# Routing of a two-layer MoE model: router on transposed residual rows, one-hot rows straight from the ranks

### Which function is being tuned?

```python
def rmsnorm(x, w):
    y = x * lax.rsqrt(jnp.mean(x * x, axis=-1, keepdims=True) + EPS)
    return y * w

def moe_swiglu(h, router_w, wg, wu, wd):
    logits = jnp.einsum('bsd,de->bse', h, router_w).astype(jnp.float32)
    top_val, top_idx = lax.top_k(logits, TOP_K)
    gates = jax.nn.softmax(top_val, axis=-1)
    combine = jnp.sum(jax.nn.one_hot(top_idx, N_EXPERTS) * gates[..., None], axis=-2)
    out = jnp.zeros_like(h)
    for e in range(N_EXPERTS):
        out = out + combine[..., e:e + 1] * swiglu(h, wg[e], wu[e], wd[e])
    return out

# layer 1
x = x + hybrid_mixer(rmsnorm(x, norm1_w[1]), ...)
h = rmsnorm(x, norm2_w[1])
x = x + moe_swiglu(h, moe_router, moe_w_gate, moe_w_up, moe_w_down)
```

### What does the change do?

The router no longer reads the normalised rows. It reads transposes of the residual rows `x`, with the norm's weight multiplied into the router's weights (`rww`, made in the second mixer from a transposed parameter tile that is eight columns wider). The factor 1/rms of a row is left out of the logits, and is multiplied into the difference of the two best logits before its exponential. Block 0 is transposed and half of the router's matmuls are put between the last matmuls of the output projection. The last split of the mixer's part (`wout_split(1, 5)`, a sub-tile of the first expert) moves behind. The one-hot rows of the first pair are built in two wide operations straight from `rank_gate`, ahead of the item count, the gates and that split. The five matmuls of the ranks stay as they are, between the two fillers. The loop's count is read at the loop's entrance on each engine.

```diff
+                if l > 0:
+                    dve.wait_ge(rw_in, 16)
+                    V.tensor_tensor(rww[:], rw[:], bc(prm[:, PRM_2:PRM_ALL].unsqueeze(2), [P, KD, E]), ALU.mult)\
+                        .then_inc(rww_ready, 1)
...
@@ ScalarE @@
+            def route():
+                sqrt_table()
+                norm_block(3, 0, x_mixed, 3)
+                for q in range(2):
+                    act.wait_ge(h2T_psum, q + 1)
+                    nc.scalar.activation(block_view(h2T, q), block_psum(q), ACT.Copy).then_inc(h2T_ready, 1)
+                act.wait_ge(h_ready, 7)
+                nc.scalar.activation(h_hi[:, 0, :], hm[:, 0, :], ACT.Copy).then_inc(h_hi_ready, 1)
+                wout_split(1, 5)
+                norm_block(3, 1, x_mixed, 4)
+                act.wait_ge(h_ready, 8)
+                nc.scalar.activation(h_hi[:, 1, :], hm[:, 1, :], ACT.Copy).then_inc(h_hi_ready, 1)
+                act.wait_ge(gate_diff, 1)
+                nc.scalar.activation(sm(6, 2), sm(6, 2), ACT.Exp).then_inc(gate_exp, 1)
...
@@ VectorE, route() @@
+                norm_block(3, 0)
+                dve.wait_ge(split_used, MIX_BASE[1] + 17)
+                add_mixed(1, 0)
+                low_rows(0)
+                dve.wait_ge(split_used, MIX_BASE[1] + 18)
+                add_mixed(1, 1).then_inc(x_mixed, 1)
+                for q in range(2, 4):
+                    dve.wait_ge(h2T_psum, q + 1)
+                    V.tensor_copy(block_view(h2T, q), block_psum(q)).then_inc(h2T1_ready, 1)
+                norm_block(3, 1)
                 dve.wait_ge(logits, 1)
...
                 V.tensor_tensor(lg, oh1, oh2, ALU.add).then_inc(sel_ready, 1)
+                chain(V.tensor_tensor(sm(6, 2), sm(10, 2), sm(8, 2), ALU.subtract))
+                V.tensor_tensor(sm(6, 2), sm(6, 2), sm(1)[:, 2:4], ALU.mult).then_inc(gate_diff, 1)
+                low_rows(1)
+
+                dve.wait_ge(sel_ready, 1)
+                dve.wait_ge(ranks, 1)
+                chain(V.tensor_tensor(t2, ps[:, 2, 0:16].rearrange("p (b e) -> p b e", b=NB), lg, ALU.mult))
+                for half in range(2):
+                    ins = V.tensor_scalar(rank_gate[:, 0, :, 1 + E * half:1 + E * half + E], t2, -1.0 - P * half, None,
+                                          ALU.add)
+                chain(ins)
+                for b in range(NB):
+                    ins = V.tensor_tensor(sel[:, b], iota.unsqueeze(1).to_broadcast([P, 3, P]),
+                                          bc(rank_gate[:, 0, b, 0:3].unsqueeze(2), [P, 3, P]), ALU.is_equal)
+                ins.then_inc(sel_built, 1)
...
+                wout_split(1, 5)
...
@@ TensorE, end of mixer(1) @@
-                    w_out(1, 1, (1,))
-                    keep_warm(6, 13)
+                    transposed_x(0)
+                    w_out(1, 1, (1,), range(2))
+                    pe.wait_ge(rww_ready, 1)
+                    pe.wait_ge(h2T_ready, 1)
+                    router(0, 0)
+                    w_out(1, 1, (1,), range(2, 4))
+                    pe.wait_ge(h2T_ready, 2)
+                    router(0, 1)
+                    transposed_x(1)
...
-            transposed_norm(3, 0, h2T_psum)
-            keep_warm(6, 4)
...
+            for h in range(2):
+                pe.wait_ge(h2T1_ready, h + 1)
+                ins = router(1, h)
             ins.then_inc(logits, 1)
-            keep_warm(6, 12)
+            keep_warm(1, 12)
             pe.wait_ge(sel_ready, 1)
...
-            keep_warm(0, 12)
-            pe.wait_ge(routed, 1)
-            last = pe.value_load(n_items[0:1, 1:2], min_val=E // 2 - 1, max_val=E - 1)
-            moe(last)
+            keep_warm(1, 5)
+            moe()
...
@@ moe() of TensorE, and in the same way of ScalarE and VectorE @@
+                pe.wait_ge(routed, 1)
+                last = pe.value_load(n_items[0:1, 1:2], min_val=E // 2 - 1, max_val=E - 1)
                 with pe.Fori(0, last) as p:
```

More of the change, by code:

```diff
@@ L65 @@
 PRM_B, PRM_N = TAPS * XT, TAPS * XT + XT
+PRM_2, PRM_ALL = PRM, PRM + KD
 C_ID, C_IOTA, C_LE, C_GE, C_ONE, C_ROT = (P * i for i in range(6))
@@ L131, in hybrid_kernel @@
         bqk = sb("bqk", [P, 4, T])
-        prm_rows = sb("prm_rows", [PRM, LAYERS, P])
-        prm = sb("prm", [P, PRM])
+        prm_rows = sb("prm_rows", [PRM_ALL, LAYERS, P])
+        prm = sb("prm", [P, PRM_ALL])
         heads8 = sb("heads8", [P, LAYERS, 3, SH])
@@ L136, in hybrid_kernel @@
         rw = sb("rw", [P, KD, E])
+        rww = sb("rww", [P, KD, E])
         rank_gate = sb("rank_gate", [P, 2, NB, NI])
@@ L218, in hybrid_kernel @@
         dense_n0 = sem("dense_n0")
+        rww_ready, h2T1_ready = sem("rww_ready"), sem("h2T1_ready")
         dt_in = [sem(f"dt_in{half}") for half in range(2)]
@@ L384, in _ @@
                 pool.dma_start(rows[PRM_N + 2:PRM], ssd_norm_d[l].rearrange("(m c) -> m c", c=P)).then_inc(prm_in, 16)
+                pool.dma_start(rows[PRM_2:PRM_ALL], norm2_d[l].rearrange("(k c) -> k c", c=P)).then_inc(prm_in, 16)
                 for i, src in enumerate((dt_bias_d, a_log_d, d_skip_d)):
@@ L480, in mixer @@
                 act.wait_ge(prm_psum, l + 1)
-                nc.scalar.activation(prm[:], ps[:, 4, 0:PRM], ACT.Copy).then_inc(prm_ready, 1)
+                nc.scalar.activation(prm[:], ps[:, 4, 0:PRM_ALL], ACT.Copy).then_inc(prm_ready, 1)
                 nc.scalar.activation(sm(3, 8), heads8[:, l, 1, :], ACT.Exp)
@@ L567, in mixer @@
                 wout_split(l, 4)
-                if l > 0:
-                    wout_split(l, 5)
+            def route():
[12 more added lines that the diff above has]
+                nc.scalar.activation(sm(6, 2), sm(6, 2), ACT.Exp).then_inc(gate_exp, 1)
             def gather_hi(p, q):
@@ L644, in pair, with moe @@
                     take_y()
-            def moe(last):
+            def moe():
                 g0, r0 = MOE_BASE, MOE_BASE // 6
@@ L660, in moe @@
                 act.wait_ge(y_zero, 1)
+                act.wait_ge(routed, 1)
+                last = act.value_load(n_items[0:1, 1:2], min_val=E // 2 - 1, max_val=E - 1)
                 with act.Fori(0, last) as p:
@@ L663, in moe @@
                 pair(last, False)
+                return last
             def dense():
@@ L713, in _ @@
             mixer(1)
[L714 to L725, removed]
-            moe(last)
+            route()
+            last = moe()
             norm(4, [x_added] * NB, (last * 4 + 5, last * 4 + 6))
@@ L819, in mixer @@
                 win_split(l, 1)
-                dve.wait_ge(prm_in, 16 * 7 * LAYERS)
+                dve.wait_ge(prm_in, 16 * 8 * LAYERS)
                 dve.wait_ge(win_out, 7 * l + 1)
@@ L987, in mixer @@
                 add_mixed(0, 1).then_inc(x_mixed, 1)
-                if l > 0:
-                    add_mixed_block1(l)
-                    wout_split(l, 5)
             def route():
@@ L995, in route, with low_rows @@
                 col = lambda i: bc(sm(i, 2).unsqueeze(2), [P, NB, E])
-                for b in range(NB):
+                def low_rows(b):
                     dve.wait_ge(h_hi_ready, b + 1)
@@ L999, in route @@
                         .then_inc(h_lo_ready, 1)
+                norm_block(3, 0)
[8 more added lines that the diff above has]
+                norm_block(3, 1)
                 dve.wait_ge(logits, 1)
-                chain(V.tensor_copy(sm(11), ps[:, 4, 0:16]))
+                chain(V.tensor_copy(sm(11), ps[:, 0, 0:16]))
                 chain(V.tensor_reduce(sm(8, 2), lg, AX.X, ALU.max))
@@ L1009, in route @@
                 chain(V.tensor_reduce(sm(10, 2), t2, AX.X, ALU.max))
-                V.tensor_tensor(sm(6, 2), sm(10, 2), sm(8, 2), ALU.subtract).then_inc(gate_diff, 1)
                 chain(V.tensor_tensor(tmp, t2, col(10), ALU.is_equal))
@@ L1015, in route @@
                 V.tensor_tensor(lg, oh1, oh2, ALU.add).then_inc(sel_ready, 1)
+                chain(V.tensor_tensor(sm(6, 2), sm(10, 2), sm(8, 2), ALU.subtract))
[12 more added lines that the diff above has]
+                ins.then_inc(sel_built, 1)
+                chain(V.tensor_reduce(sm(8, 1), ps[:, 2, 16:16 + E], AX.X, ALU.max))
+                chain(V.tensor_scalar(sm(8, 1), sm(8, 1), float(P), float(E), ALU.is_gt, ALU.mult))
+                V.tensor_scalar(n_items[:, 0:1], sm(8, 1), float(E), None, ALU.add)
+                V.tensor_scalar(n_items[:, 1:2], sm(8, 1), 0.5, float(E // 2 - 1), ALU.mult, ALU.add).then_inc(routed, 1)
                 dve.wait_ge(gate_exp, 1)
@@ L1023, in route @@
                 for half in range(2):
[L1024 to L1035, removed]
+                    ins = V.tensor_tensor(rank_gate[:, 1, :, 1 + E * half:1 + E * half + E], gts, tmp, ALU.add)
+                chain(ins)
+                wout_split(1, 5)
             def select(p, dyn, builds):
@@ L1042, in select @@
                 dve.wait_ge(cur_ready, p + 1)
[L1043 to L1046, removed]
+                if dyn:
+                    for b in range(NB):
```

(38 more changed lines are left out.)

### Where does the old version spend its time?

The page is one execution under the profiler, slowest core; times in us unless marked ns, Lnnn a source line. Parts: engine busy times, 40 slices in busy tenths (PEclk is TensorE's granted clock), DMA queues, the critical chain, the costliest instruction groups (busy, mean ns, idle before and its releaser), DMA issues.

```text
span 1542.6 us, 19268 instructions
## 1 busy us (share of the span) xinstructions
PE 1503.1 (97%) x7347; PEld 1243.0 (81%) x7347; DVE 1190.7 (77%) x881; ACT 975.6 (63%) x742; POOL 11.0 (1%) x26
## 2 busy tenths in 40 slices
PE   7999999999999999999999999999999999999996
PEld 5987788888888678888878888887888888888885
DVE  4777454444787588898888889888889888888885
ACT  4565433344556477777767776776777777777774
POOL 2000000000000000000000000000000000000000
PEclk9999999999999999999999999999999999999998
DMA  9624555554552279999999999999999998999991
GB/s 312 217 96 139 177 191 189 189 190 137 178 177 96 96 271 387 372 361 360 376 324 336 373 375 351 369 335 327 373 366 350 372 376 316 359 365 377 355 375 61
DMA packets 190583, 437.70 MB, mean 284 GB/s; under 512 B 9328, under 2 KB 13472, under 8 KB 190384
## 3 DMA queue, kind: packets, MB, share of 16 engines
q1 hardware_dynamic: 189024, 432.90, 78.0%
q0 software_dynamic: 1056, 2.19, 0.7%
q10 hardware_dynamic: 432, 1.57, 0.3%
HBM read 435.59 MB, written 1.05 MB: 283 GB/s over the span
## 4 chain that ended last, share of the span: by engine, by line
PE 91%; DVE 4%; issue 2%; ACT 2%; DMA 1%; SPq 0%; DVEq 0%; ACTq 0%
PE ps L1219 28%; PE ps L1221 28%; PE ps L1220 28%; PE ps L1523 2%; DVE w_lo L1068 1%; DVE w_lo L760 1%; PE ps L1480 1%; PE ps L1498 1%; DMA raw<-in_w_in_dram 1%; PE ps L1499 1%; ACT w_hi L584 0%; PE ps L1282 0%; PE ps L1281 0%; PE ps L1280 0%; ACT w_hi L440 0%
## 5 line engine op out<-in xcount | busy, mean ns | idle before, releaser
L1068 DVE TENSOR_TENSOR w_lo<-raw,w_hi 128x2048 fp32r<-128x2048 f32 x333 | 754.1, 2288 | 111.9 <-ACT w_hi L584 110.9
L584 ACT ACTIVATE w_hi<-raw 128x2048 fp32r<-128x2048 f32 x332 | 630.4, 1920 | 171.7 <-PE ps L1221 171.7
L1219 PE MATMUL ps<-w_hi,aT_hi 128*128 128x512 f32 (+1 forms) x1296 | 512.8, 396 | 13.9 <-DVE w_lo L760 6.1
L1221 PE MATMUL ps<-w_hi,aT_lo 128*128 128x512 f32 (+1 forms) x1296 | 504.6, 389 | 0.0
L1220 PE MATMUL ps<-w_lo,aT_hi 128*128 128x512 f32 (+1 forms) x1296 | 503.1, 388 | 0.0
L1219 PEld LDWEIGHTS ps<-w_hi,aT_hi 128*128 128x128 f32 x1296 | 244.0, 188 | 68.3 <-issue 11.6
L1221 PEld LDWEIGHTS ps<-w_hi,aT_lo 128*128 128x128 f32 x1296 | 243.8, 188 | 53.0
L1220 PEld LDWEIGHTS ps<-w_lo,aT_hi 128*128 128x128 f32 x1296 | 244.2, 188 | 48.7
L760 DVE TENSOR_TENSOR w_lo<-raw,w_hi 128x2048 fp32r<-128x2048 f32 (+2 forms) x81 | 176.9, 2186 | 109.5 <-ACT w_hi L440 109.3
L440 ACT ACTIVATE w_hi<-raw 128x2048 fp32r<-128x2048 f32 (+2 forms) x81 | 148.0, 1830 | 117.1 <-PE ps L1221 110.8
L1219 PE MATMUL ps<-w_hi,s2T_hi 128*128 128x512 f32 x544 | 213.8, 393 | 1.5 <-DVE s2T_lo L773 1.5
(11 more groups left out here) (260 smaller groups left out, 897.3 us busy)
## 6 DMA issues: line engine op xcount, KB each, us to landing
raw<-in_moe_w_gate_dram SPq DMA_DIRECT2D x112, 1024.0 KB, 6.9
raw<-in_moe_w_up_dram SPq DMA_DIRECT2D x112, 1024.0 KB, 7.5
raw<-in_moe_w_down_dram SPq DMA_DIRECT2D x112, 1024.0 KB, 7.0
raw<-in_w_in_dram SPq DMA_DIRECT2D x20, 1024.0 KB, 6.0
raw<-in_ffn_w_gate_dram SPq DMA_DIRECT2D x14, 1024.0 KB, 5.0
raw<-in_ffn_w_up_dram SPq DMA_DIRECT2D x14, 1024.0 KB, 5.0
raw<-in_ffn_w_down_dram SPq DMA_DIRECT2D x14, 1024.0 KB, 4.7
raw<-in_w_out_dram SPq DMA_DIRECT2D x8, 1024.0 KB, 5.0
```

Source lines behind the costliest of these rows:

```text
L584: nc.scalar.activation(moe_hi(pos), raw[:, slot, :], ACT.Copy).then_inc(hi_ready, 1)
L1068: V.tensor_tensor(moe_lo(pos), raw[:, pos % 6, :], moe_hi(pos).bitcast(F32), ALU.subtract)\
L1219: mm(out, lhs_hi, rhs_hi, start=start, stop=False, skip_group_check=True)
L1221: return mm(out, lhs_lo, rhs_hi, start=False, stop=stop, skip_group_check=True)
```

### What were the times without the change?

| what | before |
|---|---|
| time, median of three runs | 1541.75 us (1541.41 to 1542.61) |
| profiled execution | 1544.39 us, span 1542.6 us |
| TensorE busy | 1503.1 us, 97% of the span |
| VectorE busy | 1190.7 us, 77% |
| ScalarE busy | 975.6 us, 63% |
| share of TensorE in the chain that ended last | 91% |
| last matmul of the mixer's output projection ends | 514.4 us |
| first matmul of the first expert starts | 540.63 us |

### What was predicted before the run?

Bound: the serial chain from last projection to first expert matmul, then nearly always busy TensorE. Gather 9.2 us earlier, less its 3 us stop, gives 6.1 us; minus 0.7 (entrance) and 0.5 (clock): 1536.9 us, range 1534.0 to 1540.2.

### Did it help?

The edit hardly moved the run time (-0.43%).

The changed kernel takes 1538.86 us (median of 14 runs, 1535.84 to 1541.21) against 1545.34 us for the kernel before in 14 runs beside it. The ratio is 0.9957, 95% interval 0.9947 to 0.9967: 6.6 us faster (0.43% of 1545.34).

What follows compares the result with a forecast made beforehand.

Steps and rivals of the forecast that it cites:

- 1536.9 us from 1541.75, so 4.9 us gained: Whole kernel: predicted time 1536.9 us, range 1534.0 to 1540.2; chance of faster 0.76.
- Block 1's normalised rows end near 520.4, so 6.4 us are won: Routing, before the selection: selection starts when these rows end, near 520.4 instead of 526.81, winning 6.4 us.
- The gather starts 9.2 us earlier: Routing, after the one-hot rows: gather starts near 526.3 us instead of 535.46, 9.2 us earlier.
- Wide builds cost about 1 us: One-hot rows before the gather: two wide builds take 1 us, where six builds took 1.28 us.
- VectorE's count, gates and split stop the gather for about 3 us: Gather's fifth fill: VectorE's 4.5 us of work before its first eviction stops it about 3 us; experts start 6.1 earlier.
- The loop's entrance costs 0.7 us: Expert loop's entrance: the register loads moved there cost about 0.7 us.
- Half clock behind the stop costs some 0.5 us: After the gather's pause: lower granted clock costs some 0.5 us; 0.50 was granted after the old routing gaps.
- strongest way to be slower: Gather's pause brings half clock through several expert projections while the loop's entrance starves TensorE: 1545 us; slower given 0.04.
- A microsecond saved here is one saved at the end: From first expert matmul to the end TensorE is nearly always busy, so routing savings count in full at the end.

Runs made afterwards that it cites:

- the preparation alone: Kernel before plus wider parameter tile, two small loads at the start and weighted router weights that nothing reads, routing as before: 1541.27 us against 1544.97, ratio 0.9984.

### Why was the prediction right in its total, and where its steps missed?

Main cause of the measured 6.6 us: the shorter routing, nearly all of it from the router's half, is worth 4.9 us. That is what the whole change measured with all tiles at their old places (ratio 0.9968, 0.9957 to 0.9979); that the router's half carries it is argued from the runs of the two halves below. The rest comes from SBUF: the change's two new tiles move the later ones by 288 bytes, and the expert loop, whose instructions are the same, runs in 971.7 us in place of 974.5. With two unused tiles of that size in the old kernel and nothing else, the ratio was 0.9975 (0.9962 to 0.9988). The two shares, 4.9 and 3.9 us by these ratios, have intervals (3.2 to 6.6 and 1.9 to 5.9 us) wide enough to hold 6.6 us as their sum. The traces give 3.5 us for the routing where its clock did not fall a second time, and 2.7 us for the loop.

- *1536.9 us from 1541.75, so 4.9 us gained.* The routing was worth 4.9 us within its interval. The forecast thus fits the part that it argued about, and knew nothing of the other part. That the sum fits so well is luck, as the steps below show. So is in part that 1538.86 us lies near 1536.9: over 14 runs the old kernel takes 1545.34 us, 3.6 us more than the three runs that the forecast started from, and the gain of the loop made up for some of that.
- *Block 1's normalised rows end near 520.4, so 6.4 us are won.* Counted from the adds of block 0 (509.01 us in the old trace, 506.49 in the new), that is 11.4 us; measured 11.4 us (517.88 - 506.49). But the selection began 0.74 us later (518.62), for the 16 router matmuls of block 1 ended only at 518.58, having taken 2.63 us. So the router's matmuls, not the normalised rows, were last, and 5.7 us were won (17.84 to 12.13 us behind the adds).
- *The gather starts 9.2 us earlier.* This step failed: it starts 6.3 us earlier. Besides those 0.74 us, the ranks took 3.7 us from the end of the selection (521.27) until VectorE could use them (524.96). The forecast left 3.2 us for ranks and builds together; they took 5.4. That was too little even by the old trace: the ranks took 2.3 us there (529.58 to 531.92), and the new trace needs 1.7 us from the ranks to the gather. And the forecast has no term for the twelve fillers that stand ahead of the ranks on TensorE: in the new trace they ran at a granted clock of 0.51 (the 1.2 GHz level) and held it for 4.90 us (3.99 before), while the selection needed 2.65 us.
- *Wide builds cost about 1 us.* 1.03 us.
- *VectorE's count, gates and split stop the gather for about 3 us.* 2.6 us in the trace, at the fifth fill as forecast. So the first expert matmul came 3.6 us earlier than before with the tiles at their old places (28.0 us behind the adds, 31.6 before) and 1.1 us earlier in the profiled execution of the change, where the forecast had 6.1. Here lies what the second half of the change, the early one-hot rows, lost: with the new router alone, and one-hot rows built in the old order, the gather started 1.9 us later, but stopped for 0.56 us, and the first expert matmul came at 27.85 us behind the adds, against the 28.0 us with both halves. Timed, the router's half alone stood at 0.9948 (0.9931 to 0.9964), the whole change at 0.9957, and the one-hot half alone at 0.9989 where the preparation alone had 0.9984. The one-hot half shows no gain.
- *The loop's entrance costs 0.7 us.* It cost nothing: from the first expert matmul to the first evicted output it took 12.94 us before (553.57 - 540.63) and 13.0 us in the trace of the change at the old places (549.93 - 536.92). TensorE's stop there is 0.64 us before and 0.63 us after.
- *Half clock behind the stop costs some 0.5 us.* This term was mis-sized, and it varies with the execution. In the profiled execution of the change it held the clock at 0.51 for about 10 us; the gather's second half, the rest of the fills and the first nine expert matmuls took it at half speed, and the routing of that execution was 0.7 us longer than before. In the trace at the old places it did not happen at all, and the routing was 3.5 us shorter. The two lie 4.3 us apart. What the forecast called its strongest way to be slower thus came in part, over nine matmuls.
- *A microsecond saved here is one saved at the end.* The trace at the old places bears it out: 3.5 us up to the first evicted output, counted from the adds, 3.6 us at the last one (1019.04 us behind the adds before, 1015.42 there).

So the total was met with a gather start that was 2.9 us too early in the forecast, 1.2 us of costs (entrance and clock) that the trace at the old places does not have, and a gain in the expert loop that no step had.

### What carries over to other kernels?

Before a difference of some tenths of a per cent is put down to what was edited, compare the stretches that were not edited; if they differ, move the tiles alone: here untouched instructions ran 2.7 us shorter. When work is moved off the head of a chain, look at what it lands in front of: here the next wait (VectorE's first eviction) took back the 1.9 us that earlier one-hot rows had won. And fillers that keep TensorE busy are work in its queue; if the real matmul comes ready while they run, it waits: here a filler took 0.43 us from start to start at half clock, and 0.22 us at the full one.

### What did the runs show of the hardware?

- The place of tiles in SBUF changes the pace of matmuls that run beside VectorE, ScalarE and a DMA load of some 360 GB/s. Six traces with the tiles 288 bytes further, some with the old and some with the new routing, had 228.7 ns from start to start (971.7 to 972.1 us for the loop), two with the old places 229.4 ns (974.5 and 974.4 us). Ahead of the routing nothing moved: from the weight split that starts at 107.41 us to that at 505.52 it took 398.11 us before, and 398.10 us after (104.83 to 502.93; the first is ScalarE's, the second VectorE's).
- The change in pace depends on what runs beside the matmul. With ScalarE idle and VectorE writing a low part (`w_lo`), matmuls took 228.9 ns before and 226.7 ns in the old kernel with the two unused tiles, over some 320 of each; with VectorE idle and ScalarE writing a high part (`w_hi`), 227.9 and 228.6 ns. This points to accesses that meet, but which two they are is not shown, as the DMA runs all the time. The Trainium skill, "SBUF — State Buffer", section "SBUF: two separate sides", has it that only the port pair shared by VectorE and GpSimd causes contention on the engines' side, and that PE, ACT and VectorE's own pair never wait on anyone. That pair cannot explain what was measured: GpSimd does nothing in the loop (0.00 us busy from 560 to 1500), and the loop's time changed with the places by 0.27% (974.48 to 971.85 us). Whether one engine waits for another, or an access by itself takes longer, no run here shows.
- The granted clock of one kernel differs between executions: 0.990 to 0.993 over 14 of the changed kernel, and their spans go from 1539.4 to 1534.0 us with it. Which waits bring the lower level is not steady either, as the two traces with the same gather stop show. The Trainium skill, "TensorE: Matmul & The Clock Gate", section "What's actually happening", says of a kernel's start that the same kernel shows different numbers of slow matmuls from run to run. These traces agree, and show it in the kernel's middle: 10.2 us at the lower level behind the gather's stop in one, none in the other.
